# A six-layer transformer stack on one core: the steps between sublayers reordered, the residual additions on GpSimd

### What is the reference?

```
h = rms_norm(x, g_pre)                # in the first block also * (1 + scale) + shift
o = sublayer(h) @ w_out
x = x + rms_norm(o, g_post)           # in the first block gate * rms_norm(o, g_post)
```

### What was edited?

Four edits to steps 1 to 7 (step 0 and step 8 keep their code):

1. The additions x = x + y leave VectorE. GpSimd makes them in a new function `trans_pool`, which waits for a new semaphore `trans.y`. VectorE no longer waits for its own y and no longer adds. Step 8 still adds on VectorE.
2. `trans_pool` of a step stands ahead of `pool()` of the next sublayer in GpSimd's order.
3. ScalarE makes a square root of one element, which nothing reads, ahead of `squares(0)`.
4. ScalarE's order becomes squares 0, xsquares 0, squares 1, spread 0, xsquares 1, squares 2, spread 1, xsquares 2, squares 3, feed; VectorE's has `split(0)` ahead of `normed(1)`.

```diff
-        trans = sig("trans", "out sd sdx xn tr ev sp")
+        trans = sig("trans", "out sd sdx xn tr ev sp y")
@@ trans_act
             act_feed(f + 1)
+            a.activation(stat[:, 63:64], eps[:], ACT.Sqrt)
             squares(0)
             xsquares(0)
             squares(1)
+            spread(0)
             xsquares(1)
-            spread(0)
             squares(2)
             spread(1)
+            xsquares(2)
             squares(3)
-            xsquares(2)
             act_feed(f + 2)
             xsquares(3)
@@ trans_dve, post(t)
-                then_dve(ins)
-                v.tensor_tensor(x[:, t, :], x[:, t, :], y, ALU.add).then_inc(x_done, 1)
+                ins.then_inc(trans.y, 1)
+                if not nxt:
+                    v.wait_ge(trans.y, n + 1)
+                    v.tensor_tensor(x[:, t, :], x[:, t, :], y, ALU.add).then_inc(x_done, 1)
@@ trans_dve, order
             post(1)
+            split(0)
             normed(1)
-            split(0)
             post(2)
@@
+        def trans_pool(cur, nxt, L):
+            if not cur or not nxt:
+                return
+            for t in range(TT):
+                nc.gpsimd.wait_ge(trans.y, TT * (L - 1) + t + 1)
+                nc.gpsimd.tensor_tensor(x[:, t, :], x[:, t, :], nxt.xn[:, t, :], ALU.add).then_inc(x_done, 1)
@@ block.gpsimd
-            for l in layers:
-                l.pool()
+            for n in range(len(layers)):
+                trans_pool(qs[n], qs[n + 1], n)
+                layers[n].pool()
```

### What does the profiler show before the change?

How to read it: one execution, slowest core, us unless ns; L and a number is a source line. 1 busy time by engine, 2 the same in 40 slices (tenths; PEclk the granted TensorE clock), 3 DMA queues, 4 the chain that set the end, 5 groups by cost and what they waited for, 6 DMA issues and landing times.

```text
span 2614.8 us, 32587 instructions
## 1 busy us (share of the span) xinstructions
PE 2468.4 (94%) x12787; PEld 2001.7 (77%) x12787; DVE 1390.6 (53%) x2380; ACT 1056.6 (40%) x1994; POOL 264.1 (10%) x420
## 2 busy tenths in 40 slices
PE   6998999999988999999989999999998999999998
PEld 4677778778645778788768888888876888888887
DVE  3587676554475666653255333325866884533322
ACT  4455442342554546453454222215245652422212
POOL 3243021011000023100000000001001110000000
PEclk9999999999989999999989999999997999999999
DMA  6522375346311322142112333233321001333322
GB/s 240 187 83 78 104 250 168 96 159 194 97 45 40 119 93 65 48 135 73 44 39 73 109 97 97 93 98 105 97 92 39 21 5 33 97 97 97 97 97 73
DMA packets 152624, 253.29 MB, mean 97 GB/s; under 512 B 15663, under 2 KB 72314, under 8 KB 151449
## 3 DMA queue, kind: packets, MB, share of 16 engines
q1 hardware_dynamic: 135408, 201.25, 24.4%
q0 software_dynamic: 14816, 48.31, 5.5%
q10 hardware_dynamic: 2249, 1.65, 0.2%
HBM read 248.99 MB, written 5.32 MB: 97 GB/s over the span
## 4 chain that ended last, share of the span: by engine, by line
PE 75%; DVE 11%; ACT 8%; DMA 3%; issue 3%; SPq 0%; DVEq 0%; ACTq 0%
PE PS L220 21%; PE PS L222 20%; PE PS L221 20%; ACT tmp L757 1%; PE PS L996 1%; DVE x L813 1%; DMA mraw<-in_w_mod 1%; DMA hT_a<-in_w_mod 1%; PE PS L2443 1%; DVE w_lo L212 1%; PE PS L2448 1%; PE PS L1652 1%; PE PS L1851 1%; DVE gla_E L1234 1%; PE PS L1639 1%
## 5 line engine op out<-in xcount | busy, mean ns | idle before, releaser
L212 DVE TENSOR_TENSOR w_lo<-w_raw,w_hi 128x1024 fp32r<-128x1024 f32 (+1 forms) x344 | 412.2, 1207 | 697.0 <-ACT w_hi L205 695.9
L205 ACT ACTIVATE w_hi<-w_raw 128x1024 fp32r<-128x1024 f32 (+1 forms) x344 | 356.2, 1045 | 929.5 <-DMA w_raw<-in_ffn_w_gate_up 304.5
L220 PE MATMUL PS<-hT_hi,w_hi 128*128 128x512 f32 (+1 forms) x1728 | 659.2, 381 | 21.6 <-DVE hT_lo L825 12.2
L221 PE MATMUL PS<-hT_lo,w_hi 128*128 128x512 f32 (+1 forms) x1728 | 650.8, 377 | 0.0
L222 PE MATMUL PS<-hT_hi,w_lo 128*128 128x512 f32 (+1 forms) x1728 | 650.7, 377 | 0.0
L220 PEld LDWEIGHTS PS<-hT_hi,w_hi 128*128 128x128 f32 x1728 | 329.6, 191 | 87.0 <-issue 19.8
L222 PEld LDWEIGHTS PS<-hT_hi,w_lo 128*128 128x128 f32 x1728 | 329.7, 191 | 58.9
L221 PEld LDWEIGHTS PS<-hT_lo,w_hi 128*128 128x128 f32 x1728 | 329.9, 191 | 55.7 <-issue 0.2
L220 PE MATMUL PS<-w_hi,hT_hi 128*128 128x512 f32 (+1 forms) x640 | 257.9, 403 | 24.6 <-DVE hT_lo L825 10.4
L222 PE MATMUL PS<-w_hi,hT_lo 128*128 128x512 f32 (+1 forms) x640 | 249.6, 390 | 0.0
L221 PE MATMUL PS<-w_lo,hT_hi 128*128 128x512 f32 (+1 forms) x640 | 249.6, 390 | 0.0
(11 more groups left out here) (628 smaller groups left out, 3334.0 us busy)
## 6 DMA issues: line engine op xcount, KB each, us to landing
w_raw<-in_ffn_w_gate_up SPq DMA_DIRECT2D x176, 256.0 KB, 3.1
mraw<-in_w_mod POOLq DMA_DIRECT2D x160, 256.0 KB, 4.0
w_raw<-in_gla_w_in SPq DMA_DIRECT2D x48, 512.0 KB, 4.7
w_raw<-in_ffn_w_down SPq DMA_DIRECT2D x44, 512.0 KB, 3.7
w_raw<-in_fox_w_in SPq DMA_DIRECT2D x32, 512.0 KB, 3.9
w_raw<-in_sgu_w_in SPq DMA_DIRECT2D x24, 512.0 KB, 4.9
w_raw<-in_dn_w_in SPq DMA_DIRECT2D x24, 512.0 KB, 3.6
w_raw<-in_gla_w_out SPq DMA_DIRECT2D x16, 512.0 KB, 4.6
```

The lines of the kernel that those rows point to most:

```text
L205: nc.scalar.activation(w_hi[:, n % NS, :, 0:m], w_raw[:, n % NS, :, 0:m], ACT.Copy).then_inc(w_hidone, 1)
L212: nc.vector.tensor_tensor(w_lo[:, n % NS, :, 0:m], w_raw[:, n % NS, :, 0:m], w_hi[:, n % NS, :, 0:m].bitcast(F32), ALU.subtract).then_inc( ...
L220: nc.tensor.matmul(o, l_hi, r_hi, start=start, stop=False)
L221: nc.tensor.matmul(o, l_hi, r_lo, start=False, stop=False)
```

### How long did it take before?

| | |
|---|---|
| median of 3 runs | 2621.15 us (2619.12 to 2624.45) |
| profiled execution | 2616.78 us, its span 2614.8 us |
| busy share: TensorE matmul, weight load, VectorE, ScalarE, GpSimd | 94%, 77%, 53%, 40%, 10% |
| mean granted clock of TensorE | 0.977 of full speed |

### What happened to the run time?

Run time went up by 0.61%.

| | before | after |
|---|---|---|
| median, first comparison (4 runs each) | 2620.14 us | 2635.27 us (2634.66 to 2635.64) |
| ratio, 95% interval | | 1.0061 [1.0043, 1.0080] |
| the same pair measured again | 2617.71 us | 2637.62 us, 1.0066 [1.0049, 1.0083] |
| profiled execution, its span | 2616.78, 2614.8 us | 2635.39, 2633.7 us |
| mean granted clock | 0.977 | 0.977 |

The change costs 15 to 20 us. The predicted 2642 us is 7 us above the measured median. That median, 2635.27 us, lies inside the range and, by a hair, inside the main case's own 2635 to 2648. The interval of the ratio excludes rival 5, no change.

A forecast was written before the change was run, and what follows sets the result against it. It took the per-tile loop up to xsquares(3) to bound each step between sublayers: 10.4 us more in steps 4 to 7 and 10.7 in steps 1 to 3, together 21, on 2621 gives 2642 us; range 2627 to 2654.

The forecast's parts named there:

- main case: Whole kernel: additions on GpSimd make it slower, 2642 us, own range 2635 to 2648; chance 0.49.
- rival 5: Behind the steps: slack where TensorE waits for weight chunks takes up the shifts, no change, 2621 us; chance 0.07.
- The addition on GpSimd: Each 128x1024 addition in steps 1 to 7: 2.39 us on GpSimd, bounds 1.89 and 2.64, against 1.23 on VectorE.
- Rival 2: Additions on GpSimd near their lower bound of 1.89 us: 14 us less over 28 loops, 2628 us; chance 0.12.
- The loop: One tile, xsquares to next xsquares, in steps 1 to 7: 6.98 us with the addition on GpSimd, hand-overs 0.15.
- The lock on the last addition: End of each step: VectorE's feed of f + 2 holds GpSimd's last addition for about 1.0 us.
- Rival 1: No lock between VectorE and GpSimd, or GpSimd gets in first: 11 us instead of 21, 2632 us; chance 0.12.
- The memset's hold on normed(3): Steps 1 to 3: GpSimd's memset, now behind the additions, delays VectorE's normed(3) and f + 3 by 0.95 us.
- The clock after the gap ahead of f + 3: Steps 1 to 3: TensorE's 4.7 us gap is followed by 1.2 GHz, losing 1.6 us each, bounds 0 and 1.7.
- Rival 3: Steps 4 to 7: the clock falls at unit 1 too, 6.4 us more, 2648 us; chance 0.12.
- The table load: Ahead of squares(0) instead of between it and its root: gain 0.7 us in steps 1 to 6, nothing in 7.
- Rival 4: Reorder and table load outweigh the addition if GpSimd takes below 1.64 us; at VectorE's 1.23, 2610 us; chance 0.08.

The follow-up runs named there:

- experiment 6: Changed kernel with VectorE's feed of f + 2 moved behind normed(3): 2632.19 us, ratio to before 1.0058.
- experiment 5: Changed kernel with the memset of macc ahead of GpSimd's additions in steps 1 to 3: one run, 2637.41 us beside 2617.63 of before.
- experiment 3: Kernel before with only the early one-element square root (table load) added: 2617.35 us, ratio to before 0.9997.
- experiment 1: Changed kernel with the additions back on VectorE, new order and early square root kept: 2598.49 us, ratio to before 0.9917.
- experiment 4: Changed kernel with the last addition of each step (tile 3) back on VectorE: 2621.27 us, ratio to before 1.0010.
- experiments 3 and 10: The latter: changed kernel with all additions on VectorE, squares(3) ahead of xsquares(2), post(3) ahead of normed(2), no early square root: 2594.74 us, ratio to before 0.9907.

### Why was the prediction right, and where it was not?

- **The addition on GpSimd**: 2.39 us predicted from the two full-operand rows at 512 columns, 2.41 measured, 21 times (the other seven are the held ones). Rival 2 (1.89 us) is out. The estimate of 2.25 us, half of the figure of the Trainium skill's page "GPSIMD Engine Reference", section "Performance versus the Vector engine", is further off than the one from the rows.
- **The loop**: 6.98 predicted, 6.97 to 6.99 measured from addition to addition, 21.7 to 21.8 from first to last where I had 22.0. The two hand-overs cost 0.09 instead of 0.15.
- **The lock on the last addition**: 1.0 predicted, 0.88 measured in every step, and gone when the feed is moved (experiment 6). Rival 1 is out; it is the one that the prediction's text, ahead of the list, calls the second. The casts of split(0) and split(1), held by up to 1.2 us in the prediction, took 0.91 and 0.75 us in step 1, against 0.69 and 0.70 before. The rule of the Trainium skill's page "SBUF — State Buffer", section "Who interferes with whom", holds here.
- **The memset's hold on normed(3)**: mis-sized. I took 0.95, near the upper bound, as if normed(3) lost all that the memset still had to go; it starts 1.8 us into it, with 0.86 to go, and loses 0.66 (1.41 against 0.75), or 0.6 by experiment 5. So f + 3 comes 1.5, 1.3 and 1.9 us late in steps 1 to 3 by the comparison of the traces, where the terms gave 1.95.
- **The clock after the gap ahead of f + 3**: it falls, as predicted, but its price was mis-sized the other way. Behind f + 3 the shift grows from 1.5 to 4.2 us in step 1, from 1.3 to 2.9 in step 2, from 1.9 to 4.6 in step 3: 2.7, 1.6 and 2.7 instead of 1.6. The granted clock agrees: over 33 us from 302, 512 and 875 it is 0.90, 0.95 and 0.90, and 1.00 in these steps before. In experiment 5 it is 0.90, 0.90 and 0.95 over 33 us from 304, 514 and 877, and there step 3 is the cheap one (3.7, 3.2 and 2.3 us). My 1.6 came from a single window of step 4 of before. That the three steps come to 11.7 us, predicted 10.7, is in part luck, as the two errors go against each other. What sets how much falls in a given step is not settled.
- **Steps 4 to 7**: 2.2, 2.5, 2.9, 2.7, predicted 2.5 three times and 2.9. In step 4 unit 0 is 0.3 late and unit 1 2.2: the last tile's split sets the end. Rival 3 is out: unit 1 waits 1.51 us and keeps its clock.
- **The table load**: 0.7 in six steps in the sum. The load did move away from squares(0), but alone it gave 0.5 to 0.7 in four steps, 0.3 in one and nothing in one (experiment 3), and no time.
- **Rival 4, faster**, had its mechanism right and its price wrong. At VectorE's duration I gave it 32 us less, 11 under before; experiment 1 shows 38.5 less by the steps. The lock, the memset's hold and the clock vanish too, 15 us, and the spreads that stick out take 10 of them back. "Three clean loops would be 17.2" was wrong as well: it is 19.2 in step 1 and 18.2 in step 4. "The reorder is worth 2.8 to 4.3 us a step" measures 2.4 a step (16.5 over seven) under quick additions, 2.9 under slow ones, and both hold the early table load besides.
- **The modulation DMAs**: costed at nothing, rightly as far as step 1 shows. VectorE's first `macc` begins at 336.81, directly behind a feed, without idle time.
- **Between the steps**: costed at nothing, and this is where 2642 was too high: the steps are 1 us above the prediction, the medians 1 to 6 us below it (15 and 20 us in place of 21), and the traces hold -3.1 and -7.2 between the steps. But that column scatters from -7 to +10 over kernels whose code there is all but the same, and the two comparisons differ by as much. The +10 goes with a lower clock between steps 6 and 7 (experiment 3). The changed kernel has 0.98 in that stretch (1828 to 2244), against 0.96, and is only 1.7 us shorter there, so the clock alone doesn't explain its remainder. That stays open.

### What carries over to other kernels?

An operation on a latency loop costs its whole duration once a loop, however idle the other engine is: GpSimd at 2.4 us for VectorE's 1.2 turned a reorder that, with the early table load, gives 0.8% into a change that costs 0.6%. Cost a reorder and a move to another engine apart, and run them apart. Ahead of moving work to GpSimd, look at what VectorE runs beside it and what stands next in GpSimd's queue: here that was a microsecond a step, and a memset that held a tile's work.

### What was not expected of the hardware?

A waiting VectorE instruction was passed over. In experiment 4 the cast of split(1) began at 315.04, under GpSimd's addition (to 315.23); the memset recorded from 315.16 then ran its 2.67 us to 317.83, and the cast ended at 318.38, after 3.34 us instead of 0.73. So it did not get in between two instructions of GpSimd that follow each other directly. The cast took 3.34 us in each of steps 1 to 3. It is no rule for every such pair, as the kernel before shows in the second encounter of rows 9. There the cast that began at 244.19 waited under a subtraction of GpSimd (to 244.63), and GpSimd's next one followed directly:

```profile
244.60 0.79 POOL L1154 TENSOR_TENSOR gla_E<-gla_b 128x256 f32<-128x256 f32 x1
```

The cast ended at 244.92, long before this one's end at 245.39, so it did get in. What decides, the kind of GpSimd's next instruction (a memset there, a subtraction here) or something else, the runs don't settle.

The medians of one kernel differ by up to 0.1% from comparison to comparison (2617.7 and 2620.1 for before), single runs of before lie between 2612 and 2628. Savings of 1 to 3 us that a trace shows cleanly in its steps, as in experiments 3 and 10, are not to be had from the times.
